# Level masks made by GpSimd during the substitution, and a new order of slices, squares and transposes in the mixer

### Which function is being tuned?

```python
u = rms_norm(x, mix_pre_norm[l])
(dq, dk, dv, dz, db, da, sq, sk, sv, gate_a, gate_b) = jnp.split(u @ mix_w_in[l], split_points, axis=-1)
y_a = deltanet_branch(dq, dk, dv, dz, db, da, ...)      # l2-norms of q and k, gated delta rule
y_b = swa_sink_branch(sq, sk, sv, swa_sinks[l], cos, sin)  # rotary q and k, banded attention
...
lower = jnp.where(strict, jnp.einsum('bnhid,bnhjd->bnhij', k_beta, kc) * decay, 0.0)
a_mat = jnp.eye(CHUNK, dtype=jnp.float32) + lower
rhs = jnp.concatenate([v_beta, k_beta * jnp.exp(gc)[..., None]], axis=-1)
sol = lax.linalg.triangular_solve(a_mat, rhs, left_side=True, lower=True, unit_diagonal=True)
```

### What was edited?

The masked copies of level 4 are made in a step of their own (`cmask`) behind chunk 14, once the eleventh slice of the convolution is through; those of level 5 stay where they were. In `zb` each half of Z is transposed right after it is made. The transposes of v for tile 3 move from chunk 18 to a place between the two `invp` of chunk 19, `kmask` moves behind `vwin` and `qtr` 0, `qtr` 2 moves between the two `invd` of chunk 22, and `qtr` 3 stands ahead of the four evacuations of z in chunk 23. The squares of q go to other slots of tmp, and so the first of them waits for the fourth rotary step instead of the fifth.

```diff
--- before.py
+++ after.py
@@ -91,18 +91,18 @@
     s[11] = [("evac", 8), ("evac", 9), ("evac", 10), ("evac", 11), ("silu", 7), ("kk", 2), ("kk", 3), ("conv", 8)]
     s[12] = [("conv", 9), ("silu", 8)]
     s[13] = [("conv", 10), ("silu", 9)]
-    s[14] = [("conv", 11), ("silu", 10), ("solve",)]
+    s[14] = [("conv", 11), ("silu", 10), ("solve",), ("cmask",)]
     s[15] = [("evac", 12), ("evac", 13), ("evac", 14), ("evac", 15), ("silu", 11), ("swap", 0), ("swap", 1)]
     s[16] = [("vtr", 0), ("swap", 2), ("rope", 0), ("rope", 1)]
     s[17] = [("vtr", 1), ("swap", 3), ("zb",), ("vtr", 2)]
-    s[18] = [("qk", 0), ("qk", 1), ("rope", 2), ("rope", 3), ("vtr", 3)]
-    s[19] = [("evac", 16), ("evac", 17), ("swap", 4), ("invp", 0, 4), ("invp", 1, 4), ("rope", 4)]
-    s[20] = [("kmask",), ("vwin", 0), ("invd", 0, 4), ("qtr", 0), ("invd", 1, 4)]
+    s[18] = [("qk", 0), ("qk", 1), ("rope", 2), ("rope", 3)]
+    s[19] = [("evac", 16), ("evac", 17), ("swap", 4), ("invp", 0, 4), ("vtr", 3), ("invp", 1, 4), ("rope", 4)]
+    s[20] = [("vwin", 0), ("invd", 0, 4), ("qtr", 0), ("kmask",), ("invd", 1, 4)]
     s[21] = [("invp", 0, 5), ("vwin", 1), ("invp", 1, 5), ("qtr", 1), ("qk", 2), ("amask",)]
     s[22] = [("invd", 0, 5), ("invd", 1, 5), ("sc", 0)]
     s[23] = [("evac", i) for i in range(18, 22)] + [("zcp",), ("vx", 0), ("vx", 1)]
-    s[22].insert(0, ("qtr", 2))
-    s[23].insert(4, ("qtr", 3))
+    s[22].insert(1, ("qtr", 2))
+    s[23].insert(0, ("qtr", 3))
     s[24] = [("zx", 0), ("zx", 1), ("lq",)]
     s[25] = [("qk", 3), ("wt", 0), ("wt", 1)]
     s[26] = [("wt", 2), ("wt", 3)]
@@ -1104,11 +1104,11 @@
                         t = step[1]
                         ready(step, 5)
                         if t == 0:
-                            act.wait_ge(roped.h, roped.at(L, 5))
+                            act.wait_ge(roped.h, roped.at(L, 4))
                         if t >= 2:
                             act.wait_ge(ssq_done.h, ssq_done.at(L, t - 1))
                         for h in range(H):
-                            last = act.activation(tmp[:, 2 + t % 2, h * P:(h + 1) * P], bank(5, h * P, P), ACT.Square,
+                            last = act.activation(tmp[:, 4 + t % 2, h * P:(h + 1) * P], bank(5, h * P, P), ACT.Square,
                                                   accum_out=ssq[:, 4 * t + h:4 * t + h + 1])
                         last.then_inc(ssq_done.h, 1)
                         act.wait_ge(ssq_done.h, ssq_done.at(L, t + 1))
@@ -1536,8 +1536,6 @@
                                               blk[:, s8, :].rearrange("p c (a j) -> p c a j", a=1).to_broadcast([P, 8, 4, SB]),
                                               many(con[:, K_BLK:K_BLK + 64], 8).rearrange("p c (b j) -> p c b j", j=SB), ALU.mult) \
                                .then_inc(z1_done.h, 1)
-                        for i in range(2):
-                            s8 = slice(8 * i, 8 * i + 8)
                             dve.wait_ge(z1_done.h, z1_done.at(L, i + 1))
                             dve.transpose(Zt[:, s8, :].rearrange("p c j -> p (c j)"), Z[:, s8, :].rearrange("p c j -> p (c j)")) \
                                .then_inc(zt_done.h, 1)
@@ -1737,6 +1735,12 @@
                 pool.dma_start(gain[:, :], gpost[3 * L + n]).then_inc(g_in.h, 16)
 
             def mixer(L):
+                def level_mask(i, lev):
+
+                    s8 = slice(8 * i, 8 * i + 8)
+                    pool.tensor_tensor(Cs[:, s8, :], NN[:, s8, 0:CH], many(con[:, K_LEV + 64 * (lev - LEVELS[0]):][:, 0:64], 8),
+                                       ALU.mult).then_inc(c_done.h, 1)
+
                 def do(step):
                     k = step[0]
                     if k == "knorm":
@@ -1755,6 +1759,10 @@
                         pool.memset(sol[:, :], 0.0).then_inc(pool_link.h, 1)
                         pool.wait_ge(pool_link.h, pool_link.at(L, 1))
                         pool.memset(sol[:, :].rearrange("p (i k) -> p i k", k=SB + 1)[:, :, 0:1], 1.0).then_inc(sol_init.h, 1)
+                    elif k == "cmask":
+                        pool.wait_ge(silu_done.h, silu_done.at(L, 11))
+                        for i in range(2):
+                            level_mask(i, LEVELS[0])
                     elif k == "invp":
                         i, lev = step[1], step[2]
                         s8 = slice(8 * i, 8 * i + 8)
@@ -1765,9 +1773,7 @@
                             last = ("invp", i, lev - 1)
                             b = banks_of(last)[0]
                             pool.wait_ge(misc[b].h, misc[b].at(L, USE[last, b] + 1))
-                        pool.tensor_tensor(Cs[:, s8, :], NN[:, s8, 0:CH], many(con[:, K_LEV + 64 * (lev - LEVELS[0]):][:, 0:64], 8),
-                                           ALU.mult).then_inc(c_done.h, 1)
-                        if lev > LEVELS[0]:
+                            level_mask(i, lev)
                             used = ("invd", i, lev - 1)
                             pool.wait_ge(misc[banks_of(used)[0]].h, misc[banks_of(used)[0]].at(L, USE[used, banks_of(used)[0]] + 1))
                             pool.sem_inc(pool_begun.h, 1)
```

### What did one profiled run look like?

How to read it: one execution, slowest core, us unless ns; L and a number is a source line. 1 busy time by engine, 2 the same in 40 slices (tenths; PEclk the granted TensorE clock), 3 DMA queues, 4 the chain that set the end, 5 groups by cost and what they waited for, 6 DMA issues and landing times. The chain is left out here.

```text
span 2240.2 us, 29019 instructions
## 1 busy us (share of the span) xinstructions
PE 2212.7 (99%) x11356; PEld 1855.9 (83%) x11356; DVE 1005.5 (45%) x1422; ACT 845.0 (38%) x1499; POOL 76.0 (3%) x104
## 2 busy tenths in 40 slices
PE   7999999999999999999999999999999999999998
PEld 7888888888888888888888888887788888888887
DVE  4434324595536543442253433246944456344323
ACT  5323214655533532331252322156555335223211
POOL 0000000001000100000000000010100001000000
PEclk9999999999999999999999999999999999999999
DMA  4232222332123333222232232223312242332232
GB/s 164 94 99 96 96 97 82 124 91 67 57 76 124 107 107 99 97 94 96 84 113 94 94 103 94 95 84 123 92 57 66 84 142 89 101 102 94 94 100 79
DMA packets 71126, 215.83 MB, mean 96 GB/s; under 512 B 18928, under 2 KB 19440, under 8 KB 70256
## 3 DMA queue, kind: packets, MB, share of 16 engines
q1 hardware_dynamic: 69008, 201.82, 27.7%
q0 software_dynamic: 2016, 12.58, 1.5%
HBM read 206.77 MB, written 7.60 MB: 96 GB/s over the span
## 5 line engine op out<-in xcount | busy, mean ns | idle before, releaser
L1295 DVE TENSOR_TENSOR wlo<-raw,whi 128x1024 fp32r<-128x1024 f32 (+1 forms) x376 | 457.9, 1218 | 895.8 <-ACT whi L911 885.8
L522 PE MATMUL ps<-uhi,whi 128*128 128x512 f32 (+1 forms) x2208 | 829.8, 376 | 3.7 <-DVE wlo L1295 1.6
L523 PE MATMUL ps<-ulo,whi 128*128 128x512 f32 (+1 forms) x2208 | 821.5, 372 | 0.0
L524 PE MATMUL ps<-uhi,wlo 128*128 128x512 f32 (+1 forms) x2208 | 821.3, 372 | 0.0
L911 ACT ACTIVATE whi<-raw 128x1024 fp32r<-128x1024 f32 (+1 forms) x372 | 390.9, 1051 | 930.7 <-PE ps L524 547.2
L522 PEld LDWEIGHTS ps<-uhi,whi 128*128 128x128 f32 x2208 | 418.5, 190 | 78.3 <-issue 4.2
L524 PEld LDWEIGHTS ps<-uhi,wlo 128*128 128x128 f32 x2208 | 418.1, 189 | 72.2
L523 PEld LDWEIGHTS ps<-ulo,whi 128*128 128x128 f32 x2208 | 418.4, 189 | 69.8
L569 PE MATMUL ps<-whi,hhi 128*128 128x512 f32 x704 | 274.4, 390 | 0.0
L571 PE MATMUL ps<-whi,hlo 128*128 128x512 f32 x704 | 274.0, 389 | 0.0
L570 PE MATMUL ps<-wlo,hhi 128*128 128x512 f32 x704 | 273.9, 389 | 0.0
(11 more groups left out here) (216 smaller groups left out, 1573.6 us busy)
## 6 DMA issues: line engine op xcount, KB each, us to landing
raw<-in_wstream_dram SPq DMA_DIRECT2D x368, 512.0 KB, 3.4
x_home<-x POOLq DMA_DIRECT2D x4, 1024.0 KB, 4.3
x<-x_home POOLq DMA_DIRECT2D x2, 2048.0 KB, 8.5
gain<-in_gp_dram POOLq DMA_DIRECT2D x6, 512.0 KB, 6.0
x<-in_x_dram SPq DMA_DIRECT2D x4, 512.0 KB, 7.8
raw<-in_wstream_dram SPq DMA_DIRECT2D x8, 256.0 KB, 3.7
out_dram<-x SPq DMA_DIRECT2D x8, 256.0 KB, 2.0
rcs<-in_rope_dram POOLq DMA_DIRECT2D x2, 512.0 KB, 4.1
```

The lines of the kernel that those rows point to most:

```text
L522: pe.matmul(o, lh, bhi, start=first, stop=False)
L523: pe.matmul(o, lh, blo, start=False, stop=False)
L524: return pe.matmul(o, ll, bhi, start=False, stop=last)
L1295: dve.tensor_tensor(wlo[:, s, 0:cols], raw[:, s % RAWS, 0:cols], whi[:, s, 0:cols].bitcast(f32), ALU.subtract) \
```

### How fast was the old version?

| what | value |
|---|---|
| time, median of 3 runs | 2246.32 us (2243.83 to 2246.43) |
| profiled execution, its time / its span | 2241.95 us / 2240.2 us |
| TensorE busy | 2212.7 us (99%), mean granted clock 0.997 |
| VectorE / ScalarE / GpSimd busy | 1005.5 / 845.0 / 76.0 us |
| DMA queue of the weights, share of 16 engines | 27.7% |
| wlo split on VectorE (line 1295), mean of one | 1.218 us |

### What did the forecast say?

TensorE was taken to bound the kernel, 2212.7 of 2240.2 us busy. Terms of -5.1, -1.6 and +1.4 gave -5.3 us, so 2241.0 us was predicted, range 2237.0 to 2246.0.

### Did it help?

About level: a run takes 0.23% less time than it did.

The change made the kernel faster by 0.23%: median 2237.42 us (2234.81 to 2240.09, 11 runs) against 2241.71 us (2239.06 to 2246.43, 11 runs) for the kernel before in the same comparison; ratio 0.9977, 95% interval 0.9968 to 0.9985. So the difference is read from this comparison and not from the earlier figure.

What follows compares the result with a forecast made beforehand.

Steps and rivals of the forecast that it cites:

- the price of the early masks: Masks beside VectorE's substitution: one split took 0.9 us more beside GpSimd, holding back next split and load; 0.7 us a layer charged.
- The q transposes no longer wait for the v window, 3.5 us: First query transposes no longer stand behind the v-window copy, itself behind the key masks and VectorE's last rotary step: 3.5 us.
- The level-4 products no longer wait, and tile 16 is read out 1 us earlier, 1.6 us: Level-4 products stop waiting for GpSimd's masks; v transposes in the gap let ScalarE read tile 16 earlier: 1.6 us saved.
- The clock gives back 1.6 us: After gaps, low clock cost about 1.7 and 1.4 us; full-width matmuls between small ones return roughly half, 1.6 us.
- The prediction's strongest case for a slower kernel: Masks stretch substitution 0.9 us each, z evacuations 2.3 us late; TensorE waits 4 us more a layer, low clock 1.5; near 2252.
- The z evacuations behind the squares of q cost nothing: On ScalarE, squares of query tile 3 precede four z evacuations of 0.57 us each; margin thin, nothing charged.
- The sum: All terms over both mixers: -5.1 for waits, -1.6 for the clock, +1.4 for the masks, together -5.3 us.

### Why was the prediction wrong in its terms, though it had the direction?

The main cause of the measured 0.23% (ratio 0.9977, interval 0.9968 to 0.9985) is one part of the change: the key masks on ScalarE now stand behind the copy of the v window and the first q transposes, so TensorE no longer waits 3.5 us for that copy, and the fall of the clock behind the longer of the two waits is gone. This part alone took the kernel from 2242.43 to 2233.75 us, ratio 0.9962 (0.9949 to 0.9976), and the mean clock of all runs from 0.9964 to 0.9984. The early masks (GpSimd's masks of level 4, made beside the substitution), added to it, took most of that back: 0.9986 (0.9977 to 0.9995). So what the whole change kept shows as clock, and its waits over the whole run, 20.4 us, are nearly the 20.7 us of the kernel before.

The step of the prediction that failed most is the price of the early masks, 0.7 us a layer or 1.4 us in all; on top of the key masks' move they cost 0.24% by the ratios, about 5.4 us. Why the change as a whole kept a higher clock is shown only in part: no run holds the change without the key masks' move.

Point by point:

- **The q transposes no longer wait for the v window, 3.5 us.** Right. The wait is gone from the trace of the changed kernel, and with the key masks' move alone TensorE's waits over the two stretches (480 to 560 and 1590 to 1668 us) fell from 6.3 to 1.8 us, 3.5 us of it this wait.
- **The level-4 products no longer wait, and tile 16 is read out 1 us earlier, 1.6 us.** Wrong. The waits for Cs did go, 1.4 us of them. But the products now wait 1.0 us for the transposed Z, and the wait for tile 16 rose from 0.6 to 1.4 us: 2.4 us in place of 2.0. The prediction took ScalarE's order for what sets the read-out; a 1.15 us copy did move out from ahead of it, but ScalarE itself stood waiting for weights whose load waited for the substitution, 5.73 us instead of 3.33 us.
- **The clock gives back 1.6 us.** The direction was right and the size too small: the loss at the low clock in the two stretches went from 5.1 to 1.7 us in the profiled executions, and the mean clock of all runs rose from 0.9964 to 0.9991, about 6 us by estimate. The prediction counted two falls of the clock and left out a third of 1.7 us, behind the products of level 5. The reason given, matmuls at full width between the small ones, was not borne out as a gain of its own: with only the transposes moved the time did not change (ratio 0.9997, interval 0.9988 to 1.0006) and the loss was 5.1 us again, now at the waits for the v-window copy. The one fall of the changed kernel stands behind products of level 5 that do have transposes between them. With only the key masks moved, and no transposes between the products, one fall was left as well.
- **The masks beside the substitution cost 0.7 us a layer.** Wrong, by the most. The charge was scaled from one long split that had run beside GpSimd and taken 0.9 us more than the average. Here it was small steps of about 0.2 us that met the masks, each was held for a whole mask, and two of them took 1.30 and 1.22 us. The substitution grew from 7.11 to 9.26 us, and since the next split stands behind it on the same engine, TensorE waited 1.7 us in the first layer and 0.8 us in the second for wlo. With each early mask made twice, four steps were blocked, these waits became 2.9 and 2.8 us, and the time rose by another 3.9 us. The prediction's strongest case for a slower kernel had named this mechanism, but with 0.9 us for each mask and the z evacuations beside it.
- **The z evacuations behind the squares of q cost nothing.** Right: from 545 to 720 us, behind them in the first layer, TensorE waits 0.3 us in the kernel before and in the changed one.
- **The sum.** -5.3 us was forecast and -4.29 us measured between the medians, but by another account: waits -0.8 us where -3.7 was the sum of the terms (-5.1 and +1.4), clock -3.4 us where -1.6 was forecast. The errors offset each other; that the gain came out near the forecast is luck. The predicted time of 2241.0 us also stood on a base of 2246.32 us from three runs, where eleven runs had a median of 2241.71 us: the base was 4.6 us too high and the gain 1.0 us too large, which makes the 3.6 us between 2241.0 and the measured 2237.42 us, at the very foot of the range. Against the base of the eleven runs the predicted time is a gain of only 0.7 us.

Whether the early masks are a loss depends on the rest. With the transposes as before they cost 0.24% (0.9962 to 0.9986). With the transposes moved and each half of Z transposed before the next is made, putting the masks back beside the products did not help (0.9985, 0.9976 to 0.9994, against 0.9977, 0.9968 to 0.9985): GpSimd then begins later, TensorE arrives earlier, and the products of level 4 wait 3.2 us, behind the late masks. So the two other parts of the change each undo a good part of what the key masks' move gains, and soften each other. How the loss divides between the v transposes and the new order of Z was not run, nor were the moves of q tiles 2 and 3 apart from the v transposes. That the whole change is slower than the key masks' move alone is likely from the medians (2237.42 and 2233.75 us), but the two intervals, from different comparisons, overlap between 0.9968 and 0.9976.

### What carries over to other kernels?

Split a bundle of moves before judging it: here one reordered step on ScalarE was, by the medians, worth more than the bundle, and two of the other parts paid with new waits for the old ones they removed. Work moved to an idle engine is not free when it can hold up a busy one: charge each such instruction to the other engine at its full length when it meets a chain of short steps, and look whether that chain holds back a load. In a kernel bound by TensorE, count a wait together with the slow stretch that may follow it.

### What did the runs show of the hardware that was not expected?

Short VectorE steps with two SBUF inputs were held for the whole of a GpSimd mask, 1.30 and 1.22 us in place of about 0.2 us, one step for each mask, and GpSimd's masks did not slow down (2.56 us for two). Among longer operations the one that began second was the one drawn out. A mask that began 0.12 us behind a split took 2.22 us, and the split its usual 1.22 us (kernel before, second layer). A split that began behind a mask took 2.31 us, and that mask, begun beside an earlier VectorE step, 1.67 us in place of 1.27 us (changed kernel, first layer).

TensorE fell to the lower of its two clocks, 1.2 instead of 2.4 GHz, without any wait just before: in the changed kernel it did so behind the products of level 5, at the first scores, and the last wait listed ahead of it ended at 506.99 us. Nor did a wait always bring a fall: in the first layer of the kernel with each early mask made twice TensorE waited 2.9 us for wlo and the clock stayed at 1.00. The window of the fall in the changed kernel, and matmuls in it:

```profile
535.00:539.50 4.50, 4.50 (x24) 0.62 0.01 4
...
537.48 0.63 PE L524 MATMUL ps<-uhi,wlo 128*128 128x512 f32 x1
537.90 0.63 PE L522 MATMUL ps<-uhi,whi 128*128 128x512 f32 x1
...
539.11 0.40 PE L522 MATMUL ps<-uhi,whi 128*128 128x512 f32 x1
539.35 0.39 PE L523 MATMUL ps<-ulo,whi 128*128 128x512 f32 x1
```

The matmuls follow each other every 0.43 us at the low clock and every 0.23 us after it; TensorE counts as busy throughout, so the loss, (1 - 0.62) x 4.5 = 1.7 us, is seen in no wait. The Trainium skill, page "TensorE: Matmul & The Clock Gate", section "What's actually happening", lists two states, 1.2 and 2.4 GHz, and has it that the throttled state is the default and that activity releases it. The trace agrees on the two levels, 0.43 us being about twice 0.23 us.
